# Gate weights overlaid on the modulation's tiles, three value projections moved, state columns copied by ScalarE

### Which function is being tuned?

```python
def adaln(cvec, w, b):
    m = jax.nn.silu(cvec) @ w + b
    return m.reshape(cvec.shape[0], N_MOD, D_MODEL)

def layer(x, mods, l, p, ctx):
    ...
    x = x + 0.5 * m[2] * swiglu(hh, p['ffn1_w1'][l], p['ffn1_w3'][l], p['ffn1_w2'][l])
    hh = rmsnorm(x, g[1]) * (1 + m[4]) + m[3]
    y, ctx_out = token_mixer(hh, p, l, ctx)
    x = x + m[5] * y
    ...

def token_mixer(h, p, l, ctx):
    mq, mk, mv, mo, mg, dq, dk, dv, gm, gd = split_cols(h @ p['w_in'][l])
    ...
    gates = (mg + p['b_gate'][l]).astype(jnp.float32).reshape(B, T, 2, 2, ML_HEADS).transpose(2, 3, 0, 4, 1)
    log_i = gates[:, 0]
    log_f = jax.nn.log_sigmoid(gates[:, 1])
    h_f, st_f = mlstm_chunkwise(q, k, v, log_i[0], log_f[0], st0_f)
    ...

def mlstm_chunkwise(q, k, v, log_i, log_f, state):
        ...
        C_new = decay[..., None, None] * C + jnp.einsum('bhs,bhsd,bhsv->bhdv', w, kc, vc)
        n_new = decay[..., None] * n + jnp.einsum('bhs,bhsd->bhd', w, kc)
        ...
```

### What was edited?

In FFN1 the tiles of the modulation's weights (`aw`) change places with the token tiles `x1b` and `x2`. The gates' weights and tables, which before lay over `x1b` and `x2`, now lie over `aw` and are loaded once the modulation's last product is done; the states of the first head wait for FFN1's last product, and the attention's small tables are loaded at the start. The attention's value projections ("av", 1, 0 to 2) leave the streams woven into its first two heads and stand at the end of the mLSTM, two before the last head's transposes and one among the first head's norms. The copy of `den`'s two columns for each ST token goes from VectorE to ScalarE, with a semaphore of its own (`dna`).

```diff
@@ -132,9 +132,9 @@
     T.sil = [at(33792 + 2048 * i, [512]) for i in range(2)]
     T.w2 = at(37888, [NFF * 512], BF16)
 
-    T.x1b = at(60416, [KC, 256])
-    T.x2 = at(68608, [KC, 512])
-    T.aw = [at(84992 + 8192 * i, [KC, 512], BF16) for i in range(2)]
+    T.aw = [at(60416 + 8192 * i, [KC, 512], BF16) for i in range(2)]
+    T.x1b = at(76800, [KC, 256])
+    T.x2 = at(84992, [KC, 512])
     T.arow = [t[0:2, 0:512] for t in T.stage]
 
     T.hmT = at(0, [KC, NOWN], BF16)
@@ -240,7 +240,7 @@
 
         "pj", "pa", "pv",
 
-        "x", "xa", "xv", "dn", "s", "sd",
+        "x", "xa", "xv", "dn", "dna", "s", "sd",
 
         "qi",
 
@@ -386,7 +386,7 @@
 
 def attn_fills(h):
     return ([("F", "aq", h, g) for g in range(2)], [("F", "ak", h, g) for g in range(3)],
-            [("F", "av", (h + 1) // 2, i) for i in ((0, 1, 2) if h % 2 else (3, 4, 5)) if h < 7 and h > 0])
+            [("F", "av", (h + 1) // 2, i) for i in {1: (3, 4), 2: (5,), 0: (), 7: ()}.get(h, (0, 1, 2) if h % 2 else (3, 4, 5))])
 
 
 def attn_stream(h):
@@ -421,10 +421,22 @@
             core = core[:3] + [("HN", h - 1)] + core[3:6] + [("TR", h - 1, 0)] + core[6:8] + [("TR", h - 1, 1)] + core[8:]
         out += weave(core, rest[h])
         out.append(("SQ", 2, h))
-    out += [("HN", 3), ("TR", 3, 0), ("TR", 3, 1)] + [t for t in attn_stream(0) if t[0] != "F"]
+    v = [("F", "av", 1, i) for i in range(3)]
+    out += [("HN", 3), v[0], v[1], ("TR", 3, 0), ("TR", 3, 1), ("MS", 0, "q0"), ("MS", 0, "k0"), v[2], ("MS", 0, "q1"), ("KC", 0),
+            ("PM", 0, "q1"), ("PM", 0, "k1"), ("PM", 0, "k2")]
     for h in range(8):
         out += weave(attn_core(h), attn_stream(h + 1) if h < 7 else [])
     return out + [("SA", 2, 7), ("HA", 7), ("TA", 7)]
+
+
+def counted(tokens, engine):
+
+    n, out = {"A": 0, "V": 0}, {}
+    for t in tokens:
+        e = engine(t)
+        n[e] += 1
+        out[t] = (e, n[e])
+    return out
 
 
 ORDER = mixer_order()
@@ -434,6 +446,8 @@
 STOK = [t for t in ORDER if t[0] == "S"]
 ATOK = [t for t in ORDER if t[0] == "AV"]
 STTOK = [t for t in ORDER if t[0] == "ST"]
+
+DN_AT = counted(DTOK, lambda t: "A" if t[0] == "ST" else "V")
 SCTOK = [t for t in ORDER if t[0] == "SC"]
 AOTOK = [t for t in ORDER if t[0] == "AO"]
 MSTOK = [t for t in ORDER if t[0] == "MS"]
@@ -477,16 +491,6 @@
     return "A" if t[0] in ("D", "IB", "ST", "MS", "KC") else "V"
 
 
-def counted(tokens, engine):
-
-    n, out = {"A": 0, "V": 0}, {}
-    for t in tokens:
-        e = engine(t)
-        n[e] += 1
-        out[t] = (e, n[e])
-    return out
-
-
 FILL_AT = counted(FILLS, fill_engine)
 X_AT = counted(XTOK, x_engine)
 
@@ -557,20 +561,20 @@
             Y.dma_start(out=x[:].rearrange("p k n -> p (k n)"), in_=I["xT"][:, c0:c0 + KC * n]).then_inc(S.xld[g], 16)
             c0 += KC * n
 
-    Y.wait_ge(S.hh, 6)
-    Y.wait_ge(S.ad_md, 14)
-    Y.wait_ge(S.g_pad, 1)
+    Y.dma_start(out=T.gat, in_=I["g_att"]).then_inc(S.a_in, 16)
+    Y.dma_start(out=T.lamt.rearrange("p a b -> p (a b)"), in_=I["lamv"].rearrange("a b -> (a b)").partition_broadcast(128)).then_inc(S.a_in, 16)
+
+    Y.wait_ge(S.ad_mm, 14)
     Y.dma_start(out=T.gb[:], in_=I["b_gate"]).then_inc(S.g_in, 16)
     with nc.allow_non_contiguous_dma(reason="tiny state_m load"):
         Y.dma_start(out=T.m0s[:], in_=I["sm"]).then_inc(S.g_in, 16)
     Y.dma_start(out=T.gmu[:], in_=I["mu"]).then_inc(S.g_in, 16)
     Y.dma_start(out=T.gmh[:], in_=I["g_mh"]).then_inc(S.g_in, 16)
     Y.dma_start(out=T.n0[:], in_=I["sn"]).then_inc(S.g_in, 16)
+
+    Y.wait_ge(S.o, 48)
     for d in range(2):
         Y.dma_start(out=T.C0[d][:], in_=I["sC"][d, 0].rearrange("(dc p) v -> p dc v", p=128)).then_inc(S.cl[d], 16)
-
-    Y.dma_start(out=T.gat, in_=I["g_att"]).then_inc(S.a_in, 16)
-    Y.dma_start(out=T.lamt.rearrange("p a b -> p (a b)"), in_=I["lamv"].rearrange("a b -> (a b)").partition_broadcast(128)).then_inc(S.a_in, 16)
 
     Y.wait_ge(S.g_ao, 1)
     with nc.allow_non_contiguous_dma(reason="tiny state_m store"):
@@ -588,7 +592,7 @@
             Y.wait_ge(S.xa, n)
             Y.dma_start(out=O["nC"][u, d, h].rearrange("(dc p) v -> p dc v", p=128), in_=T.Co[i % 4].rearrange("p (c v) -> p c v", c=2)).then_inc(S.cst[i % 4], 16)
             if t == STTOK[-1]:
-                Y.wait_ge(S.dn, DTOK.index(t) + 1)
+                Y.wait_ge(S.dna, DN_AT[t][1])
                 Y.dma_start(out=O["nnT"], in_=T.nn[:]).then_inc(S.g_st, 16)
 
                 for j in range(4):
@@ -757,12 +761,15 @@
     pool_ffn1_loads(k)
 
     for b in range(4):
+        if b == 2:
+
+            G.wait_ge(S.ad_mm, 14)
+            G.dma_start(out=T.wg.rearrange("p a b c -> p (a b c)"), in_=I["w_gate"]).then_inc(S.g_wg, 16)
         pool_ml_load(k, b)
+    G.dma_start(out=T.perm[:], in_=I["aconst"][:, 0:128]).then_inc(S.a_ck, 16)
+    G.dma_start(out=T.blk[:], in_=I["aconst"][:, 128:256]).then_inc(S.a_ck, 16)
     G.wait_ge(S.hh, 6)
     G.wait_ge(S.ad_md, 14)
-    G.dma_start(out=T.perm[:], in_=I["aconst"][:, 0:128]).then_inc(S.a_ck, 16)
-    G.dma_start(out=T.blk[:], in_=I["aconst"][:, 128:256]).then_inc(S.a_ck, 16)
-    G.dma_start(out=T.wg.rearrange("p a b c -> p (a b c)"), in_=I["w_gate"]).then_inc(S.g_wg, 16)
     for t in T.FX:
         G.memset(t[:, 0:512], 0.0)
     for t in T.FO:
@@ -968,6 +975,15 @@
         inst.then_inc(S.o, 1)
 
 
+def den_bank(k, t):
+
+    i = DTOK.index(t)
+    if i:
+        e, n = DN_AT[DTOK[i - 1]]
+        k.nc.tensor.wait_ge(k.S.dna if e == "A" else k.S.dn, n)
+    return k.T.ps[5]
+
+
 def x_bank(k, t):
 
     T, S, E = k.T, k.S, k.nc.tensor
@@ -1059,7 +1075,6 @@
 
 def pe_mixer(k):
     T, S, E = k.T, k.S, k.nc.tensor
-    den = T.ps[5]
     one = T.onesb[:, 0:1]
     for t in ORDER:
         kind = t[0]
@@ -1122,7 +1137,7 @@
             u, h, d = t[1:]
             ps = x_bank(k, t).bitcast(F32)
             B = T.mh[h % 2]
-            E.wait_ge(S.dn, DTOK.index(t))
+            den = den_bank(k, t)
             E.wait_ge(S.xv, X_AT[("KT", u, h)][1])
             E.wait_ge(S.pa, max(FILL_AT[f][1] for f in of_head(h, "v")))
             for dc in range(2):
@@ -1210,7 +1225,8 @@
             if n == 0:
 
                 E.wait_ge(S.sd, len(STOK))
-                E.wait_ge(S.dn, len(DTOK))
+                E.wait_ge(S.dna, DN_AT[STTOK[-1]][1])
+                E.wait_ge(S.dn, DN_AT[ATOK[-1]][1])
             if i == 0:
                 E.wait_ge(S.qk, qk_count(h, "q0"))
                 E.wait_ge(S.kb, h + 1)
@@ -1535,7 +1551,10 @@
             A.activation(out=T.ibc[d][:], in_=ps[:, 0:256], func=AF.Exp, bias=T.colo[:, 6, r:r + 1]).then_inc(S.xa, 1)
         elif kind == "ST":
             i = STTOK.index(t)
+            u, h, d = t[1:]
             A.wait_ge(S.x, XTOK.index(t) + 1)
+            c = ((u * 2 + d) * 4 + h) * 2
+            A.copy(T.nn[:, c:c + 2], T.ps[5][:, 0:2]).then_inc(S.dna, 1)
             if i >= 4:
                 A.wait_ge(S.cst[i % 4], 16 * (i // 4))
             A.copy(T.Co[i % 4], T.pst[XTOK.index(t) % 2][:].bitcast(F32)).then_inc(S.xa, 1)
@@ -1955,11 +1974,6 @@
                 for st in range(2):
                     inst = V.tensor_scalar(T.kw[u][:, d, st, :], ps[:, st * 256:(st + 1) * 256], T.colo[:, 4 + st, r:r + 1], None, ALU.mult)
             inst.then_inc(S.xv, 1)
-        elif kind == "ST":
-            u, h, d = t[1:]
-            V.wait_ge(S.x, XTOK.index(t) + 1)
-            c = ((u * 2 + d) * 4 + h) * 2
-            V.tensor_copy(T.nn[:, c:c + 2], den[:, 0:2]).then_inc(S.dn, 1)
         elif kind == "PF":
             h, d = t[1:]
             V.wait_ge(S.x, XTOK.index(t) + 1)
@@ -1994,7 +2008,7 @@
             ch.inc(V.tensor_tensor(t4, dv, em, ALU.max))
             ch.wait()
             V.scalar_tensor_tensor(out=t4, in0=dv, scalar=-1.0, in1=t4, op0=ALU.mult, op1=ALU.max).then_inc(S.dn, 1)
-            V.wait_ge(S.dn, DTOK.index(t) + 1)
+            V.wait_ge(S.dn, DN_AT[t][1])
             V.reciprocal(T.r4[:, u, 4:8], T.r4[:, u, 0:4]).then_inc(S.rr, 1)
             V.wait_ge(S.rr, i + 1)
             V.wait_ge(S.tf, i + 1)
```

### Where does the old version spend its time?

One profiled execution on the slowest core, in us unless ns is written; L12 is line 12 of the kernel. 1 busy time (PEld: TensorE's weight loads), 2 busy tenths in 40 slices (PEclk: granted clock), 3 DMA queues, 4 the chain that ended last, 5 costly groups with the idle time before them and its releaser, 6 DMA issues.

```text
span 1267.3 us, 19973 instructions; the slowest of 8 cores (1246.7 to 1267.3 us)
## 1 busy us (share of the span) xinstructions
PE 1114.7 (88%) x7006; PEld 607.0 (48%) x7006; DVE 462.9 (37%) x1008; ACT 386.5 (30%) x822; POOL 76.5 (6%) x141
## 2 busy tenths in 40 slices
PE   1399999999999969899999858888877999989998
PEld 0144444444444425554665534555544458646565
DVE  1331213311112545532543545656643335312211
ACT  2311110011111233334334246776654113311100
POOL 2001000000100010000000011111011000100000
PEclk8599999999999989987999879999976999989999
DMA  9972992054983024222043072200044904994211
GB/s 199 207 127 37 159 173 38 1 80 87 155 152 67 1 41 82 38 67 59 26 101 75 27 126 60 46 31 25 11 74 93 176 1 72 171 184 77 48 39 63
DMA packets 30451, 104.46 MB, mean 82 GB/s; under 512 B 7892, under 2 KB 17236, under 8 KB 21780
## 3 DMA queue, kind: packets, MB, share of 16 engines
q0 software_dynamic: 15920, 81.60, 38.2%
q1 hardware_dynamic: 14436, 21.59, 5.5%
HBM read 173.22 MB, written 11.55 MB: 146 GB/s over the span
## 4 chain that ended last, share of the span: by engine, by line
PE 69%; DMA 12%; ACT 7%; DVE 5%; issue 5%; POOL 1%; ACTq 0%; SPq 0%; DVEq 0%; POOLq 0%
PE ps L829 13%; PE ps L907 9%; PE ps L1016 8%; PE ps L946 7%; PE ps L1323 7%; DMA wring<-f1w 6%; PE ps L966 5%; PE ps L1005 4%; DMA arena<-w_ada 4%; PE ps L1000 3%; PE ps L1259 3%; DMA wring<-f2w 2%; ACT arena L1609 2%; PE pst L1056 2%; PE ps L1337 2%
## 5 line engine op out<-in xcount | busy, mean ns | idle before, releaser
L829 PE MATMUL ps<-hh,wring 128*128 128x512 bf16 x1056 | 232.9, 381 | 12.9 <-DVE hh L1686 9.6
L1719 DVE TENSOR_TENSOR arena<-arena,ps 128x512 bf16<-128x512 f32 (+1 forms) x110 | 69.6, 634 | 299.7 <-PE ps L829 210.1
L829 PEld LDWEIGHTS ps<-hh,wring 128*128 128x128 bf16 x1056 | 102.0, 98 | 141.4 <-issue 22.3
L1410 ACT ACTIVATE arena<-ps 128x512 f32<-128x512 f32 (+1 forms) x110 | 60.9, 555 | 320.8 <-PE ps L829 226.6
L1016 PE MATMUL ps<-hh,wring 128*128 128x512 bf16 (+1 forms) x704 | 140.4, 349 | 4.0 <-ACT arena L1440 2.4
L946 PE MATMUL ps<-hh,wring 128*128 128x512 bf16 (+1 forms) x704 | 117.5, 330 | 6.0 <-DMA wring<-f2w 5.1
L907 PE MATMUL ps<-arena 128*128 128x512 bf16 x528 | 114.8, 379 | 0.0
L1016 PEld LDWEIGHTS ps<-hh,wring 128*128 128x128 bf16 x704 | 66.2, 99 | 63.2 <-issue 17.6
L946 PEld LDWEIGHTS ps<-hh,wring 128*128 128x128 bf16 x704 | 69.1, 98 | 53.8 <-issue 10.0
L907 PEld LDWEIGHTS ps<-arena 128*128 128x128 bf16 x528 | 51.4, 98 | 62.1 <-issue 0.4
L1005 PE MATMUL ps<-wring,hh 128*128 128x256 bf16 x576 | 68.6, 273 | 0.1
(11 more groups left out here) (240 smaller groups left out, 1299.1 us busy)
## 6 DMA issues: line engine op xcount, KB each, us to landing
arena<-w_ada POOLq DMA_DIRECT2D x18, 1024.0 KB, 17.6
wring<-w_ml POOLq DMA_DIRECT2D x14, 1024.0 KB, 9.4
wring<-f1w POOLq DMA_DIRECT2D x8, 1024.0 KB, 39.6
wring<-f2w POOLq DMA_DIRECT2D x8, 1024.0 KB, 13.8
arena<-w_mg POOLq DMA_DIRECT2D x6, 1024.0 KB, 24.9
arena<-f1w POOLq DMA_DIRECT2D x8, 704.0 KB, 20.6
arena<-f2w POOLq DMA_DIRECT2D x4, 1408.0 KB, 27.1
nC<-stage SPq DMA_DIRECT2D x16, 256.0 KB, 2.2
```

Of the source, the lines that this page charges most:

```text
L829: inst = E.matmul(ps[:, 0:n], wv[:, kc, j * 128:(j + 1) * 128], T.hh[:, g, kc, 0:n], start=(kc == 0), stop=(kc == KC - 1))
L1410: A.activation(out=T.sil[idx % 2][:, 0:n], in_=T.ps[2 * (idx % 3)][:, 0:n], func=AF.Silu).then_inc(S.sil, 1)
L1719: V.tensor_tensor(dst, T.sil[idx % 2][:, 0:n], T.ps[2 * (idx % 3) + 1][:, 0:n], ALU.mult).then_inc(S.mul, 1)
```

### How fast was the old version?

| | us |
|---|---|
| median of 3 runs | 1269.46 |
| lowest of them | 1268.4 |
| the profiled execution's own time | 1268.41 |
| its span, on the slowest core (core 5) | 1267.3 |
| spans of the 8 cores | 1246.7 to 1267.3 |
| TensorE matmul busy | 1114.7 (88%) |
| VectorE busy | 462.9 (37%) |
| ScalarE busy | 386.5 (30%) |
| GpSimd busy | 76.5 (6%) |

### Did it help?

New time over old: 0.9914, so faster.

| | before | after |
|---|---|---|
| median | 1269.46 us | 1259.39 us |
| profiled execution's span, slowest core | 1267.3 us | 1258.6 us |
| TensorE matmul busy on that core | 1114.7 us | 1116.5 us |

The ratio of the times is 0.9914, with a 95% interval of 0.9886 to 0.9941. Executions in which one die was slowed by a lower clock are left out of this and all later ratios. The change saves 0.9%, some 11 us by the ratio and 10 by the medians.

The account below looks back on a forecast made before the run. The prediction took TensorE (88% busy) to bound the whole kernel. Gates 12 us, end of the mLSTM 3 plus 2 of clock, and states' columns 5 made 22 us, less some 2 for later waits: 1249 us, range 1239 to 1260.

Parts of the forecast that it names:

- the gates: At the gates: weights and tables loaded during FFN1 remove TensorE's 7.3 us wait; with smaller terms, 12 us saved.
- the value projections: End of the mLSTM: two projections fill TensorE's 7.0 us wait for the last head's output; net 3 us, plus 2 of clock.
- the states' columns: In the mLSTM: TensorE's 9.6 us of waits for VectorE's small copy shrink with the copies on ScalarE; net 5 us.
- The clock's term there: At the first gate matmuls: about 1.8 us more come back from a clock that no longer falls.
- Two smaller terms of the gates: At the gates: 1.5 us for two fills held up by ScalarE's late start; 2.6 us before transposes shrinks to about 1.3.
- 2 us of clock: End of the mLSTM: moving the three value projections there wins 2 us of clock besides the net 3 us.
- The 2 us for later losses: Whole kernel: later waits take back some 2 us of the 22 us summed.
- The way to a slower kernel: Last state to first softmax: longer chain at low clock, gate time back before transposes; 1274 us; slower by over 2%: 0.02.

### Why was the prediction right in its direction and too large?

The forecast was 1249 us with a range up to 1260, made of 12 us from the gates, 5 from the value projections, 5 from the states' columns, less 2. The kernel took 1259.39 us, 10 us less than before by the medians and 11 by the ratio, where 20 were forecast. That this lies in the range, by 0.6 us, is owed to the width of the range and not to the sum: of its three gains the first came at three quarters of its size, the second not at all, and how much of the third came is open.

**The main cause is the gates.** With their part of the change alone the kernel took 1261.16 us against 1270.62, a ratio of 0.9928 (0.9905 to 0.9951), or 9.1 us, of the 0.9914 of the whole. The traces agree, in the mean of the cores: in the whole change the stretches of the gates are 8.9 us shorter, the mLSTM up to its last prefix product 5.2, and all from there to the attention's last score product 3.1 longer, 11.0 us in all. Before, TensorE stood about 7 us for a load that was issued only when its place came free; now the load goes out 79 us before its use. The place came free earlier because the weights now lie over the modulation's weights, whose last product is done during FFN1.

**The clock's term there was right and a little small.** The forecast gave 1.8 us for gate matmuls at the lower clock after the idle time. On core 7 before, the first eight took 3.59 us and the next eight 1.78:

```profile
475.25 3.59 PE L1028 MATMUL ps<-hh,arena 128*64 128x512 bf16 x8 [6.71 <-DMA arena<-w_gate]
478.64 1.78 PE L1028 MATMUL pst<-hh,arena 128*64 128x256 bf16 x8
```

Without the wait they took 1.91 and 1.04 us, 2.4 us less together. TensorE had been idle for 6.71 us before the slow ones; they ran at a granted clock (the share of its full clock that TensorE is given) of 0.50, the lower of its two levels (1.2 GHz), the eight in 1.91 us at 1.00, the upper (2.4 GHz). The Trainium skill ("TensorE: Matmul & The Clock Gate", Part 1) has the clock pass either half or all of its pulses and nothing between, and the trace agrees: 0.50 and 1.00, 3.59 and 1.91 us.

**Two smaller terms of the gates failed.** The forecast took 1.5 us for two projections held up by ScalarE's late start. That wait was 1.49 us on core 7 and is still 1.35, as it belongs to ScalarE's table load of 1.28 us and not to its late start. The Trainium skill ("ScalarE: Activation LUTs", What ACT_TABLE_LOAD costs) states about 1283 ns for the load, as the trace has it, and about 1380 ns more for a drain at each switch. With the second figure the trace does not agree: before, on core 7, ScalarE had no idle time ahead of the load, and the whole switch took 1.3 us, from 490.30 to 491.61:

```profile
489.88 0.42 ACT L1476 ACTIVATE arena<-arena 64x256 f32<-64x256 f32 x1
490.32 1.28 ACT L1440 ACT_TABLE_LOAD   x1
491.61 0.60 ACT L1440 ACTIVATE arena<-ps 128x512 bf16<-128x512 f32 x1
```

The forecast also took 1.3 of the 2.6 us before a group of gate transposes, as if the gates' chain came late. That wait is 2.6 us before, after, and with the gates' part alone: it stands between two groups of transposes, the second of which needs ScalarE's copies of the first. An earlier chain can't shorten it. So 12 us became about 9: by the mean of the cores 6.2 up to the first gate matmul and 2.7 up to the transposes.

**The value projections were forecast at 5 us and gave none.** With their move alone the kernel took 1272.32 us against 1270.62 (1.0015, 0.9997 to 1.0032), and the whole change without the move had 0.9915 against 0.9914. Three steps failed.

First, the idle time at the mLSTM's end was counted as time to be won. TensorE stands there in a chain of VectorE and ScalarE, and the chain kept its length. In the mean of the cores the granted clock from the last state product to the first score product rose from 0.65 to 0.83, and the wait for the last head's output fell from 7.0 to 3.5 us. But the stretch took 24.7 us before and after, and 24.5 with the moved projections cut to an eighth, at a clock of 0.72. The higher clock had nothing on the path to shorten.

Secondly, the 5.4 us taken out of the attention were counted as mostly returned. TensorE's work is on the path there only in part. These are two score products in a row in the attention's second head, with a projection between them (before, core 0) and without one (after, core 1):

```profile
786.10 0.40 PE L1234 MATMUL ps<-arena 64*128 64x256 bf16 x4
...
786.42 1.92 PE L1005 MATMUL ps<-wring,hh 128*128 128x256 bf16 x16
...
788.28 0.39 PE L1234 MATMUL ps<-arena 64*128 64x256 bf16 x4
...
788.76 2.30 ACT L1604 ACTIVATE arena<-ps 128x512 bf16<-128x512 f32 x4 [0.61 <-PE ps L1234]
```

```profile
784.19 0.40 PE L1250 MATMUL ps<-arena 64*128 64x256 bf16 x4
...
785.66 0.38 PE L1250 MATMUL ps<-arena 64*128 64x256 bf16 x2 [0.75 <-ACT arena L1628]
```

From the one to the next it is 2.18 us with the projection, and ScalarE then waits 0.61 us for the score product. It is 1.47 us without it, and TensorE waits for ScalarE; the score products themselves take 0.4 us in both. So a projection of 1.92 us that leaves such a step gives back some 0.7 us.

Thirdly, the move was counted to win 2 us of clock, and where the clock mattered it lost some. Here is the second head of the attention, from the first head's last product of exponentials and values to its own, with eight projections before on core 0 (stretch, length, busy time and instructions of TensorE, its weight loads, VectorE, ScalarE, GpSimd, granted clock, DMA):

```profile
763.99:791.42 27.43, 22.87 (x202) 14.35 (x206) 17.55 (x44) 18.28 (x43) 3.28 (x4) 1.00 0.09 17
```

and with six after, on core 1 and on core 0, and the one value projection left in it on core 1:

```profile
761.60:789.07 27.47, 21.75 (x173) 12.16 (x174) 15.63 (x41) 18.32 (x43) 3.27 (x4) 0.94 0.15 29
```

```profile
753.86:783.06 29.20, 23.37 (x173) 13.81 (x173) 15.51 (x40) 18.25 (x43) 3.27 (x4) 0.89 0.14 25
```

```profile
781.15 3.00 PE L1021 MATMUL ps<-wring,hh 128*128 128x256 bf16 x16
```

TensorE does fewer instructions, ScalarE the same, and the head is no shorter. Its granted clock was 1.00 on all eight cores before and 0.86 to 0.94 on all eight after. The projection left in it took 3.00 to 3.60 us, where each had taken 1.92. Without that 1.1 us more the head would on core 1 have taken about 26.4 us, an estimate from these rows: what the two absent projections gave, the clock took back. On core 0 the clock had also fallen at the head's start, and over the eight cores the head took 27.5 to 29.4 us, 28.4 in the mean against 27.4. That the fall comes with the move is shown from both sides: with the move alone the head's clock was 0.81 to 0.94, and with the projections put back into the changed kernel it was 1.00 and the head 27.4 us, each on all eight cores. What exactly in the thinned head brings the clock down is not shown. Its total work isn't it, as the clock fell too (0.90 to 0.93) when one of the projections left was computed three times in a row and another twice. Then no score product came for 7.08 us, the head took 31.6 us, and the kernel 1263.78.

**The states' columns were forecast at 5 us.** Where they act, in the mLSTM from its first to its last prefix product, the change took 145.1 us against 150.3, and the column part alone 146.5. The waits shrank by less than the 9.6 us for VectorE's copy (9.4 on core 7): 4.5 us in two waits now end with VectorE's scaling of the keys, which the same products wait for, and ScalarE's copies brought waits of their own (1.3 and 2.8 us). From there to the last score product 2.1 us are lost again with the column part alone, but 1.8 us also with the gates' part alone, which leaves the columns as they were, so most of that loss is not this part's. How much of this part reaches the kernel's time stays open: the whole change without the moved projections (0.9915) and the gates' part alone (0.9928) differ by less than their intervals.

**The 2 us for later losses** are about the attention's: 214.3 us from first to last score product in place of 212.2. In every kernel measured beside the one before, one of the heads that had taken 27.4 us took about 29 on at least three of the eight cores, at a lower granted clock. The move accounts for a part (214.1 us when alone), but 213.6 without it shows that it isn't the sole reason. Why these falls of the clock come in other heads than before was not settled. They come without the move and without the columns too, if on fewer cores.

**The way to a slower kernel** that the forecast named, a longer chain to the first softmax and the gate time come back as a wait before the transposes, did not come about: that chain kept its 24.7 us and that wait its 2.6.

### What carries over to other kernels?

An idle bottleneck engine is worth its idle time only if what it waits for is brought forward, as with the gate weights loaded 79 us early over tiles that die sooner. To fill the wait with other work pays only if that work was on the path where it came from: look at the step that it lengthens with and without it (here 2.18 and 1.47 us, so 0.7 us for a projection of 1.92). And look at the granted clock of the stage that is thinned: here what was left ran slower (3.00 to 3.60 us for the projection of 1.92) and took the rest back. Before counting a wait that "X ended", look at what else the same instruction needs and when that was ready, since the next one in line takes over.

### What did the runs show of the hardware?

After about 7 us without a matmul TensorE's next eight 128x512 gate matmuls took 3.59 us, and 1.91 us when there was no idle time before them: the price of a pause was not the pause alone, but 2.4 us more over 16 matmuls. A higher clock is worth nothing where TensorE isn't on the path: at the mLSTM's end the granted clock rose from 0.65 to 0.83 in the mean of the cores, and the stretch kept its 24.7 us. And less work can mean a lower clock: with two projections fewer the attention's second head fell from 1.00 to between 0.81 and 0.94 on every core of the changed kernel and of the one with the move alone, and the same 16 matmuls took 2.95 to 3.60 us in place of 1.92.
